# Hybrid decoder layer: the samples' cross attention head by head inside the prompt's cross stage, with the residual kept in HBM meanwhile

**Profiler page.** The page is one execution under the profiler, slowest core; times in us unless marked ns, Lnnn a source line. Parts: engine busy times, 40 slices in busy tenths (PEclk is TensorE's granted clock), DMA queues, the critical chain, the costliest instruction groups (busy, mean ns, idle before and its releaser), DMA issues. The chain is left out here.

```text
span 2023.6 us, 27819 instructions
## 1 busy us (share of the span) xinstructions
PE 1841.5 (91%) x10936; PEld 1626.3 (80%) x10936; DVE 1188.6 (59%) x1697; ACT 482.5 (24%) x866; POOL 590.2 (29%) x436
## 2 busy tenths in 40 slices
PE   6998888689998899899869889999999999999995
PEld 6998555345555898789739879999999999999984
DVE  7886599857766338433332797455555544545447
ACT  4021332144455424222221341100100100110021
POOL 3331489710000224321014713322233222322220
PEclk9999898899999999999979999999999999999997
DMA  5214522010000215300451211111111111111102
GB/s 161 100 42 57 174 94 94 24 40 1 1 1 1 96 43 170 125 32 0 166 212 52 98 38 42 42 45 49 41 41 41 52 41 41 41 49 45 41 15 88
DMA packets 42717, 128.45 MB, mean 63 GB/s; under 512 B 12464, under 2 KB 18736, under 8 KB 40016
## 3 DMA queue, kind: packets, MB, share of 16 engines
q1 hardware_dynamic: 39984, 105.17, 15.8%
q0 software_dynamic: 1792, 18.88, 2.4%
q10 hardware_dynamic: 864, 3.34, 0.5%
HBM read 118.81 MB, written 8.56 MB: 63 GB/s over the span
## 5 line engine op out<-in xcount | busy, mean ns | idle before, releaser
L252 POOL CAST w_hi<-raw 128x1024 fp32r<-128x1024 f32 x90 | 98.7, 1096 | 811.6 <-issue 318.9
L281 PE MATMUL ps<-xo_hi,w_hi 128*128 128x384 f32 (+1 forms) x1248 | 291.8, 332 | 17.5 <-DVE xo_lo L2643 5.4
L281 PE MATMUL ps<-xo_lo,w_hi 128*128 128x384 f32 (+1 forms) x1248 | 289.2, 329 | 0.0
L281 PE MATMUL ps<-xo_hi,w_lo 128*128 128x384 f32 (+1 forms) x1248 | 289.1, 329 | 0.0
L281 PEld LDWEIGHTS ps<-xo_hi,w_hi 128*128 128x128 f32 x1248 | 217.2, 189 | 21.8 <-issue 12.8
L254 POOL TENSOR_TENSOR w_lo<-raw,w_hi 128x1024 fp32r<-128x1024 f32 x90 | 221.1, 2456 | 7.2
L281 PEld LDWEIGHTS ps<-xo_lo,w_hi 128*128 128x128 f32 x1248 | 217.4, 189 | 0.2
L281 PEld LDWEIGHTS ps<-xo_hi,w_lo 128*128 128x128 f32 x1248 | 217.1, 188 | 0.0
L2596 DVE TENSOR_TENSOR xo<-ps,xo 128x768 f32<-128x768 f32 (+1 forms) x160 | 108.4, 719 | 130.4 <-PE ps L281 130.4
L377 DVE SCALAR_TENSOR_TENSOR x<-u_prompt,vecs,x 128x1024 f32<-128x1024 f32 x120 | 164.7, 1373 | 3.4
L2548 DVE TENSOR_TENSOR ffn_g_prompt<-ffn_g_prompt,ffn_rstd 128x1024 f32<-128x1024 f32 x22 | 67.6, 3073 | 165.8 <-ACT ffn_g_sample L2413 165.8
(11 more groups left out here) (349 smaller groups left out, 3305.7 us busy)
## 6 DMA issues: line engine op xcount, KB each, us to landing
raw<-in_units SPq DMA_DIRECT2D x128, 512.0 KB, 3.3
xs_keys<-in_cache_k_t SPq DMA_DIRECT2D x8, 1024.0 KB, 8.2
xs_vals<-in_cache_v_t SPq DMA_DIRECT2D x16, 512.0 KB, 13.0
x<-in_x_t SPq DMA_DIRECT2D x8, 544.0 KB, 8.6
out_y_t<-x SPq DMA_DIRECT2D x2, 1792.0 KB, 6.9
out_old<-in_x_t ACTq DMA_DIRECT2D x6, 544.0 KB, 4.8
mla_wq<-in_w_q_t SPq DMA_DIRECT2D x1, 1536.0 KB, 8.4
out_kv_latent_t<-c SPq DMA_DIRECT2D x1, 1088.0 KB, 12.3
```

What stands on the lines that cost most here:

```text
L252: nc.gpsimd.tensor_copy(K.w_hi[:, s, :], K.raw[:, s, :]).then_inc(K.hi_done[s], 1)
L281: mm = nc.tensor.matmul(out(at, n), w, x(k, at, n), start=first and k == 0 and p == 0, stop=last and k == len(tiles) - 1 and p == 2)
```

**Starting point.**

| | us |
|---|---|
| median of 3 runs | 2028.88 |
| lowest, highest | 2028.09, 2034.81 |
| the profiled execution: its span, first to last instruction (its own time is not recorded apart from that) | 2023.6 |
| TensorE busy in the span (PE) | 1841.5 (91%) |
| VectorE, GpSimd, ScalarE busy | 1188.6, 590.2, 482.5 |
| moved by DMA | 128.45 MB, mean 63 GB/s |

**Task.**

```python
D_MODEL, SEQ, DEC_BATCH, DEC_SEQ = 1024, 1024, 8, 8
N_MEM, X_HEADS, X_HEAD_DIM = 256, 4, 256

def cross_attend(h, mem_k, mem_v, p):
    B, S, _ = h.shape
    q = (h @ p['w_xq']).reshape(B, S, X_HEADS, X_HEAD_DIM)
    s = jnp.einsum('bshd,bnhd->bhsn', q, mem_k, preferred_element_type=jnp.float32) * X_SCALE
    pr = jax.nn.softmax(s, axis=-1).astype(mem_v.dtype)
    o = jnp.einsum('bhsn,bnhd->bshd', pr, mem_v).reshape(B, S, X_HEADS * X_HEAD_DIM)
    return o @ p['w_xo']

def layer(x, ...):
    ...
    x = x + rms_norm(m, p['g_post_mix'])
    xa = cross_attend(rms_norm(x, p['g_pre_x']), mem_k, mem_v, p)
    x = x + rms_norm(xa, p['g_post_x'])
    f, ffn_new = conv_glu_ffn(rms_norm(x, p['g_pre_ffn']), ffn_buf, p)
    x = x + rms_norm(f, p['g_post_ffn'])
```

**Change tried.**

`sample_cross_stage` goes. In `cross_stage`, each head scores all eight sequences' 8 queries against that head's keys, in four groups of 32 rows with two sequences each; softmax rows lie on 128 partitions. The division by the sum moves from the probabilities to the copy of the sums. All of this uses one PSUM bank (7); the prompt's sums use one bank (6) where they used two. The keys and values of a head lie in the space of `K.x`, which is written to the output array `y_t` in `out_stage` and loaded back at the start of `ffn_stage`. The loop over heads is written out. On the host, `cache_k_t` and `cache_v_t` are ordered by head.

```diff
 # out_stage, SyncE
             sp.dma_start(K.A.mem_v_t, mem_v[:, :, :]).then_inc(stored, 16)
+            for k in range(KD):
+                sp.wait_ge(added, k + 1)
+                sp.dma_start(K.A.y_t[:, k, :], K.x[:, k, :]).then_inc(K.x_kept, 16)
             sp.wait_ge(stored, 32)
 # prompt_cross_stage, now cross_stage
+        room = K.x[:, :, :].rearrange("p k t -> p (k t)")
+        s_keys = room[:, 0:DEC_B * 2 * N_MEM].rearrange("p (b k n) -> p b k n", b=DEC_B, k=2)
+        s_vals = room[:, DEC_B * 2 * N_MEM:DEC_B * 4 * N_MEM].rearrange("p (b n d) -> p b n d", b=DEC_B, n=2)
...
         @block.sync
-            load_units(sp, K, fed)
-            for s in range(2):
-                sp.wait_ge(used[s], base + XH)
-            for b in range(4):
-                sp.dma_start(K.xs_keys[:, b, :, :], K.A.cache_k_t[b]).then_inc(K.xs_keys_in[b], 16)
-            for v in range(8):
-                sp.dma_start(K.xs_vals[:, v, :], K.A.cache_v_t[v // 2, :, v % 2, :]).then_inc(K.xs_vals_in[v], 16)
+            def unit(h, s):
+                sp.wait_ge(K.split_done[s], K.fed + h)
+                sp.dma_start(K.raw[:, s, :], K.A.units[2 * (K.fed + h) + s]).then_inc(K.unit_in[s], 16)
+            def sample_keys(h):
+                if h > 0:
+                    sp.wait_ge(s_scored, h)
+                sp.dma_start(s_keys, K.A.cache_k_t[h]).then_inc(s_keys_in, 16)
+            def sample_values(h):
+                if h > 0:
+                    sp.wait_ge(s_summed, h)
+                sp.dma_start(s_vals, K.A.cache_v_t[h]).then_inc(s_vals_in, 16)
+            unit(0, 0)
+            unit(0, 1)
+            sp.wait_ge(K.x_kept, 16 * KD)
+            sample_keys(0)
+            sample_values(0)
+            unit(1, 0)
+            unit(1, 1)
+            for h in range(1, XH):
+                sample_keys(h)
+                if h < XH - 1:
+                    unit(h + 1, 0)
+                sample_values(h)
+                if h < XH - 1:
+                    unit(h + 1, 1)
         @block.tensor
+            def sample_scores(h):
+                pe.wait_ge(s_staged, 2 * h + 2)
+                pe.wait_ge(s_keys_in, 16 * h + 16)
+                if h > 0:
+                    pe.wait_ge(s_out, 2 * h)
+                for k in range(2):
+                    for j in range(PAIR):
+                        for g in range(SG):
+                            mm = nc.tensor.matmul(s_score[side(g)], s_q[:, k, PAIR * g + j, :],
+                                                  s_keys[:, PAIR * g + j, k, :], start=k == 0 and j == 0,
+                                                  stop=k == 1 and j == PAIR - 1)
+                mm.then_inc(s_scored, 1)
+            def sample_turn(h):
+                pe.wait_ge(s_exped, h + 1)
+                for n in range(2):
+                    mm = nc.tensor.transpose(s_turn[:, n * P:(n + 1) * P], s_prob[:, n * P:(n + 1) * P], K.ident[:, :])
+                mm.then_inc(s_turned, 1)
+            def sample_sums(h):
+                pe.wait_ge(s_turned_copied, h + 1)
+                pe.wait_ge(s_vals_in, 16 * h + 16)
+                for j in range(PAIR):
+                    for n in range(2):
+                        for g in range(SG):
+                            mm = nc.tensor.matmul(s_acc[side(g), j, :], s_prob_t[:, n, side(g)],
+                                                  s_vals[:, PAIR * g + j, n, :], start=n == 0, stop=n == 1)
+                mm.then_inc(s_summed, 1)
+            def sample_turn_sums(h):
+                pe.wait_ge(s_sums_out, h + 1)
+                for j in range(PAIR):
+                    for f in range(2):
+                        mm = nc.tensor.transpose(s_out_acc[:, j, f, :], s_sums[:, j, f * P:(f + 1) * P], K.ident[:, :])
+                mm.then_inc(s_feature_major, 1)
+            SAMPLES = {1: sample_scores, 4: sample_turn, 5: sample_sums}
...
                 for i in range(QT):
...
+                    if i == QT - 1:
+                        sample_turn_sums(h)
                     if i % 2 == 1:
...
+                    if i in SAMPLES:
+                        SAMPLES[i](h)
         @block.scalar
+                    if g == 1:
+                        sample_exp(h)
...
+                take_sample_sums(h)
                 copy_turned(h, GROUPS - 1)
         @block.vector
             set_q(0)
+            dve.wait_ge(K.x_kept, 16 * KD)
+            nc.vector.memset(s_q, 0.0).then_inc(s_cleared, 1)
             set_q_odd(0)
-            def body(h, more):
+            for h in range(XH):
...
-                nc.vector.tensor_copy(xq_sample[:, bass.ds(2 * h, 2), :], q[:, :, SEQ:T]).then_inc(sample_kept, 1)
+                stage_samples(h)
...
+                    if i == 2:
+                        sample_top(h)
+                    if i == 5:
+                        copy_sample_turned(h)
...
                 copy_out(h, GROUPS - 1)
+                keep_samples(h)
-def sample_cross_stage(nc, K, xo, xq_sample):
...
 # ffn_stage
         @block.sync
+            for k in range(KD):
+                sp.dma_start(K.x[:, k, :], K.A.y_t[:, k, :]).then_inc(K.x_back[k], 16)
             sp.dma_start(hist[:, :, :, :], K.A.state_ffn_t).then_inc(hist_in, 16)
             load_units(sp, K, PASS_PAIRS - 1)
...
 # new_x, VectorE
+                if p == 0:
+                    dve.wait_ge(K.x_back[k], 16)
                 dve.wait_ge(z_scaled, p * KD + k + 1)
                 nc.vector.tensor_tensor(x_at, x_at, z_at, ALU.add).then_inc(x_added, 1)
```

More of the change, by code:

```diff
@@ L1782, in out_stage, with cross_stage @@
     K.fed += OUT_PAIRS + KV_PAIRS
-def prompt_cross_stage(nc, K, halves, rstd, mem_k, mem_v, xo, xq_sample):
+def cross_stage(nc, K, halves, rstd, mem_k, mem_v, xo):
     with ExitStack() as ctx:
@@ L1800, in prompt_cross_stage @@
         prob_t = sb("prob_t", [P, 2, 2, 2 * P])
-        top, neg_top, den, inv = (sb(x, [P, QT]) for x in ("top", "neg_top", "den", "inv"))
+        top, neg_top, den, inv = (K.causal[:, j * QT:(j + 1) * QT] for j in range(4))
         hi, lo = halves
@@ L1806, in prompt_cross_stage, with side @@
                              "normed", "turned", "turned_copied"))
-        q_odd_set, sample_kept, summed, out, inverted = (
-            sem(x) for x in ("q_odd_set", "sample_kept", "summed", "out", "inverted"))
+        q_odd_set, summed, out, inverted = (sem(x) for x in ("q_odd_set", "summed", "out", "inverted"))
+        SG, PAIR = 4, DEC_B // 4
+        R = 32
+        room = K.x[:, :, :].rearrange("p k t -> p (k t)")
+        s_keys = room[:, 0:DEC_B * 2 * N_MEM].rearrange("p (b k n) -> p b k n", b=DEC_B, k=2)
+        s_vals = room[:, DEC_B * 2 * N_MEM:DEC_B * 4 * N_MEM].rearrange("p (b n d) -> p b n d", b=DEC_B, n=2)
+        s_q = room[:, DEC_B * 4 * N_MEM:DEC_B * (4 * N_MEM + 2 * R)].rearrange("p (k b r) -> p k b r", k=2, b=DEC_B)
+        s_prob, s_prob_t, s_sums = sb("s_prob", [P, N_MEM]), sb("s_prob_t", [P, 2, P]), sb("s_sums", [P, PAIR, XD])
+        s_top, s_neg_top, s_den, s_inv = (K.causal[:, j * QT:j * QT + XH] for j in range(4, 8))
+        s_keys_in, s_vals_in, s_cleared, s_staged, s_scored, s_top_found, s_top_ready = (
+            sem(x) for x in ("s_keys_in", "s_vals_in", "s_cleared", "s_staged", "s_scored", "s_top_found", "s_top_ready"))
+        s_exped, s_inv_ready, s_turned, s_turned_copied, s_summed, s_sums_out, s_feature_major, s_out = (
+            sem(x) for x in ("s_exped", "s_inv_ready", "s_turned", "s_turned_copied", "s_summed", "s_sums_out",
+                             "s_feature_major", "s_out"))
         block = ctx.enter_context(nc.Block())
         turn = K.ps[:, 5, :].rearrange("p (n c) -> p n c", n=2)
-        fed = XH - 1
+        fed = XH
         def score(i):
             return K.ps[:, 3 + i % 2, 0:N_MEM]
+        sums = K.ps[:, 6, :].rearrange("p (f c) -> p f c", f=2)
+        s_score, s_turn = K.ps[:, 7, 0:N_MEM], K.ps[:, 7, 0:2 * P]
+        s_acc = K.ps[:, 7, :].rearrange("p (j d) -> p j d", j=PAIR)
+        s_out_acc = K.ps[:, 7, :].rearrange("p (j f r) -> p j f r", j=PAIR, f=2)
+        def side(g):
+            return slice(g * R, (g + 1) * R)
         @block.gpsimd
@@ L1855, in scores @@
                 for k in range(2):
-                    mm = nc.tensor.matmul(score(i), q[:, k, i * P:(i + 1) * P],
-                                          mem_k[:, bass.ds(2 * h + k, 1), :].rearrange("p a n -> p (a n)"),
+                    mm = nc.tensor.matmul(score(i), q[:, k, i * P:(i + 1) * P], mem_k[:, 2 * h + k, :],
                                           start=k == 0, stop=k == 1)
                 mm.then_inc(scored, 1)
+            def sample_scores(h):
[10 more added lines that the diff above has]
+                mm.then_inc(s_scored, 1)
@@ L1861, in _ @@
+            def sample_turn_sums(h):
[5 more added lines that the diff above has]
+            SAMPLES = {1: sample_scores, 4: sample_turn, 5: sample_sums}
             for s in range(2):
                 project(0, s, 0, KD)
```

(179 more changed lines are left out.)

**After the run.** The edit saved 0.85% of the run time.

| | before | after |
|---|---|---|
| median, us | 2030.56 (4 runs) | 2013.65 (4 runs, 2009.82 to 2017.76) |
| ratio after / before, 95% interval | | 0.9915 (0.9893 to 0.9936) |
| span of the profiled execution, us | 2023.6 | 2015.9 (its own time 2017.76) |
| TensorE busy in the span, us | 1841.5 | 1842.6 |
| moved by DMA, MB | 128.45 | 137.44 |

The kernel is faster by 17 us (2030.56 - 2013.65). In a second comparison the unaltered changed kernel took 2009.75 us beside 2031.54, ratio 0.9908 (0.9890 to 0.9925): 19 us by the ratio, 22 by the medians.

What follows compares the result with a forecast made beforehand. TensorE was taken as full in the first three heads, so moved arithmetic shows there. Removing 38.5 us of serial stage less 13.5 us in the heads gains 25; 2028.88 - 25 + 1 for the reload = 2005 us, range 1998 to 2014.

Steps and rivals of the forecast that it cites:

- The serial stage: Samples' cross attention alone, between the prompt's last sums and the samples' last transposes: removing it is worth 38.5 us.
- TensorE mostly waits: Samples' cross attention after the last head: TensorE busy 35.25 of 57 us; removed waits gain 38.5 - 13.5 = 25 us.
- The arithmetic in the heads: Each head adds score products 1.3 us, value products 1.2 and transposes 0.8: 3.4 us a head, 13.5 in all.
- The last head has idle time and may hide a part: Last head may hide part of its added 3.4 us, but its chain gets more small steps on VectorE and ScalarE.
- The residual's store: Residual written out, 4.4 MB in eight pieces: 12 to 15 us, lying within the first head's query projection.
- The reload: Residual read back at the feed-forward: delays its second weight pair, costing about 1 us.
- The way to the other side: Residual's store, first keys and values, and reload each fully exposed, 17 us each: 51 us, giving 2055 us; slower: 0.02.

**Why the prediction was right in direction, and a quarter short.**

The main cause of the gain: the samples' serial stage, which held 43.88 us between the prompt's last sums and the feed-forward's first product, is gone. With that stage left out alone the kernel before fell from 2032.77 to 1989.68 us (41 us by the ratio, interval 36 to 47; 40.3 us in the trace). TensorE was busy for 23.75 of the 43.88 us; for the other 20.1 it waited, above all for the stage's own softmax and its second keys and values:

```profile
1021.88 0.49 PE L2066 MATMUL ps<-ident,xs_prob 128*128 128x128 f32 x2 [2.00 <-DVE xs_prob L2135]
...
1032.36 5.32 PE L2056 MATMUL ps<-xs_keys,xs_qd 128*32 128x256 f32 x64 [4.54 <-DMA xs_keys<-in_cache_k_t]
...
1041.12 0.44 PE L2066 MATMUL ps<-ident,xs_prob 128*128 128x128 f32 x2 [2.41 <-DVE xs_prob L2135]
1042.97 5.13 PE L2079 MATMUL ps<-xs_vals,xs_prob_t 128*32 128x512 f32 x32 [1.41 <-DMA xs_vals<-in_cache_v_t]
```

The change moves the stage's arithmetic into the heads, which grow by 16.0 us, and pays for the room with the residual's round trip, 5.6 us: by the traces 21.6 of the 39.9 us saved are given back. The forecast was a gain of 24 us; measured were 17 us, and 19 us in a second comparison; 18.3 us by the traces. The stated range, 1998 to 2014 us, holds the median of 2013.65 by 0.35 us, and two of its four runs lie above it: that it held is partly luck.

- **The serial stage, forecast 38.5 us.** It was right, and slightly low: 39.9 us, since the seam to the feed-forward also shrank, from 5.4 to 4.0 us.
- **"TensorE mostly waits", and the waits are what is gained.** Only in part. In the 38.5 us TensorE was busy for 23.75 and waited for 14.7, so the forecast of 25 us could not be waits alone. What went is 16.2 us of waits (20.1 less the 4.0 that remain) and 23.75 us of products; the same products take some 17.6 us in the heads (4.4 us in each of four), which grew by 16.0. So some 6 us of the gain came from cheaper products, and under 2 from idle time in the heads. That the products are cheaper goes with the granted clock: it was 0.68 and 0.73 in the serial stage's first scores and value products, between the waits, and is 1.00 in the heads.
- **The arithmetic in the heads, forecast 3.4 us a head and 13.5 in all.** That it shows in the heads was right, the size off: 16.0 us. The price was taken as if a row's 64 instructions were 64 products of the program. With the right count the same rows give 2.7 and 2.5, too much, since those rows had the lower clock (2.7 times 0.68 is 1.8): two errors partly cancelled, which is luck. With the products issued twice a full head grew by 3.4 to 3.5 us and the whole stretch by 15.5 us.
- **"The last head has idle time and may hide a part".** It hid little: the last head grew by 3.6 us, the others by about 4.2.
- **The residual's store, forecast as hidden within the query projection of the first head.** This step failed. The estimate asked when the bytes would be out, and the projection did not wait for that; but SyncE must issue the eight stores before the mixer's output stage can end, and the issue took 9.39 us. TensorE's idle time at that seam grew from 5.41 to 11.07 us. With the round trip alone added to the kernel before, the seam was 11.05 us and the kernel slower by 0.33% (0.20 to 0.46); with the stores issued in the next stage instead the seam was 5.39 us again, though the time fell by only 1 to 3 us, within the intervals. Why the issue took so long stays open: the DMA engines were busy throughout it (408 GB/s), and no run separates an issue that is slow by itself from one held up by the bytes ahead of it.
- **The reload, forecast as 1 us.** It cost nothing: the weights come 3 us later after the feed-forward's first product than before, GpSimd waits for them, and TensorE's time from there to the end is 968.2 us in both.
- **The way to the other side, three exposures of 17 us.** None was exposed in that form. The store shows by its issue, 5.6 us; the first keys were there when TensorE came to them; the reload is hidden.

Together: 24 forecast, less 5.6 for the stores' issue, less 2.5 for the products, plus 1.4 for the shorter seam and 1 for the reload, is 18.3 us.

What the Trainium skill says bears on two of these points. "DMA: Bandwidth & Descriptors", section "Issuing engines are not separate DMA queues", says that the time a sequencer needs to initiate a DMA is usually small relative to the DMA itself. Here a single issue of 0.34 us, for a store that took 4.2 us to land, agrees. For the eight stores in a row it is a fifth (median 1.24 us to issue, 6.3 to land), and since one is issued after the other they add up to 9.39 us, which is what the end of the stage waited for. "TensorE: Matmul & The Clock Gate", Part 3, says that products with few output rows run concurrently when each goes to its own group of 32 PSUM partitions. The trace agrees: 32 instructions of 32 rows took 1.87 us, 0.058 each, where eight of 128 rows with the same 256 columns took 1.73, 0.216 each (1014.65 to 1016.38): 3.7 times.

**What to carry to other kernels.**

A stage that runs alone because its work is small is worth its whole length, waits included; folded into a neighbour that keeps TensorE full, its arithmetic is paid nearly in full even where that neighbour has idle time, so price it by what one pass takes there, at the clock granted there, not by what is idle. Count a trace's instructions against the program's before dividing a row. And a transfer whose bytes are hidden can still cost by its issue: put a series of stores where the issuing engine doesn't have to finish for a stage to end.

**What the runs showed of the hardware.**

- SyncE's issues are not of one length: 0.34 us for a single store, 1.24 us (median) for each of eight stores in a row behind another 2 MB, 5.31 us for the same eight behind two weight loads, 3.77 us for the eight loads back. In the 9.39 us of the first eight the DMA engines moved 408 GB/s; over the stretch that holds the 5.31 us (836.8 to 843) it was 232.
- The samples' scores took 1.87 us a head in the heads and 2.67 in the serial stage (5.35 and 5.32 us for four heads), 0.70 of the time, at a granted clock of 1.00 against 0.68 in the two rows of the serial stage.
- The prompt's attention stage, which the change doesn't touch, took 260.4 to 261.6 us in five of seven profiles and 268.0 in two, from its first weight load to the next stage's first load. The two that were longer, the first profile after the change and that of the kernel without the serial stage, have a granted clock of 0.66 and 0.69 in a stretch where the others have 1.00 (the upper of its two levels, 2.4 GHz; 0.66 and 0.69 are means of time at that and at 1.2 GHz). The stretch in the first profile after the change and in the second:

```profile
420.00:430.00 10.00, 8.09 (x36) 7.18 (x37) 2.57 (x3) 3.14 (x5) 0.00 (x0) 0.66 0.00 0
```

```profile
420.00:430.00 10.00, 10.00 (x47) 6.27 (x45) 4.03 (x5) 3.15 (x6) 0.00 (x0) 1.00 0.00 0
```

In both profiles' first 10 us of that stage, behind 4.8 to 5.3 us of idle time, the clock was low (0.70 and 0.75); only the first dropped again at 420 us. Kernel, code and data of these two are the same, so 7.5 us of scatter lie in this alone. The two come from separate comparisons, and whether the chip has a part in it stays open; but the four runs of each comparison scatter alike (2009.82 to 2017.76 and 2009.11 to 2015.30 us).
